# Branch projections of two mixers: three products on split weights, or one plain product on the weights as loaded

## Chip, cores, metric

The kernel runs on all 8 cores of one Trainium2 chip. The time is device microseconds of the slowest core. Engines are named as in the profile: PE is TensorE's matmul side, PEld its weight load, DVE VectorE, ACT ScalarE, POOL GpSimd, SP the queue that issues the DMAs.

## What is computed

One layer of a decoder with three token mixers side by side (a chunked linear attention, GLA; stick-breaking attention, SB; a sparse attention, NSA), their outputs projected, gated and summed, and then an MLP:

```python
h = _rms(x, ln_mix_g[l])
proj = h @ w_in[l]
...
o_gla = _gla(gq, gk, gv, ga, gr, ...)
o_sb = _stick_breaking(sq, sk, sv)
o_nsa = _nsa(nq, nkc, nvc, nks, nvs, nkw, nvw, ngate, ...)
g_a, g_b, g_c = jnp.split(jax.nn.sigmoid(mgate), N_BRANCHES, axis=-1)
merged = (g_a * (o_gla @ w_br_gla[l]) + g_b * (o_sb @ w_br_sb[l])
          + g_c * (o_nsa @ w_br_nsa[l]))
x = x + merged @ w_out[l]
h = _rms(x, ln_mlp_g[l])
x = x + jnp.square(jax.nn.relu(h @ w_up[l])) @ w_down[l]
```

Sequence 1024, width 1024, everything float32. The three branch weights are 512 x 1024 each. The change is about `o_gla @ w_br_gla` and `o_nsa @ w_br_nsa`.

## The kernel before

Each core works on its own 128 tokens (a tile of 128 rows) as queries, and on all tokens as keys and values. The program is a chain of stages, each a block in which every engine has its own list of instructions written out by hand: keys, values and decays; GLA and the compression; the sparse attention; `stick_breaking` (11 steps, 0 to 10); `merge_and_mlp`.

**The weight stream.** All weights pass through one numbered stream of 160 slots. A slot is 256 rows x 512 columns of a weight (512 KB), loaded by one DMA into a stage buffer (`stage`, 24 of them late in the program). `stream_block` writes down the order. Slots 60 to 79 belong to the stick-breaking block: 60 to 71 are three groups of gate columns (`w_mg`; `DURING`), 72 to 75 are `w_br_gla` (`GLA_BR`, two halves of 512 columns with two slots each), 76 to 79 are `w_br_nsa` (`NSA_BR`). Slots 80 to 95 belong to the merge: `w_br_sb` (80, 81), the last gate group (82 to 85; `LATE_MG`), `w_br_sb` (86, 87), `w_out` (88 to 95). From 96 on come `w_up` and `w_down`.

**Split products.** A weight slot is split into a high part and a low part, both in the reduced type fp32r: `high` (line 267, usually ACT) casts the stage into `wh`, `low` (line 279, usually DVE) writes stage minus `wh` into `wl`. The other operand is split the same way (`hH`, `hL`). `product_unit` (line 302) then adds three matmuls for each 128 rows of the weight, high times high, high times low and low times high, each 128x128 by 128x512:

```python
for wt, xt in ((WH, XH), (WH, XL), (WL, XH)):
```

A slot is two such groups of 128 rows: six matmuls. There are seven pairs of `wh`/`wl` buffers, used in turn; a split waits until PE has used the slot that had the pair before (`w_used` counts slots in order).

**Whole products.** A group marked `whole=True` isn't split. `whole_slot` (line 318) multiplies the float32 stage by a float32 operand, one matmul call for each 128 rows, so two calls a slot. Only `w_br_sb` is done so (slots 80, 81, 86, 87), with `oS` as the stationary operand.

**When a stage is free.** `load` (line 250, in SP's list) waits for the stage's earlier slot: if that slot is split, for its low part (`w_low`), if it is whole, for PE's use of it (`w_used`). SP issues in slot order, so one load that waits holds up all behind it.

**Order in stick_breaking.** The table `IN_STEP` says how many slots PE multiplies in each of the 11 steps, `SPLIT_IN_STEP` how many ACT and DVE split in each step; `SPLITS_AHEAD` says how many slots of the next block are split within this one. In steps 8, 9 and 10 PE multiplies the 3, 3 and 2 slots of `GLA_BR` and `NSA_BR`; each step also has the attention's own work, four 128x128 float32 products for the values (line 1991) among it. Lines 1974, 1975, 1983, 1984 sum the softplus terms, whose split halves `sspH`, `sspL` DVE makes at lines 2083 and 2085.

**Operands of the two branches.** GLA's output is turned and kept as `oG`: ACT casts the high part (line 1354), DVE subtracts to the low part (line 1442). NSA's output is kept the same way as `oN`: ACT at line 2059, DVE at line 2104 in step 1 of stick_breaking.

**The merge.** ACT copies `oS` (line 2247), takes the sigmoids of the gates (2250, 2251) and splits slots between; DVE multiplies and sums the three branches (2308, 2303, 2314); PE turns the sum (line 2154), multiplies `w_out` (operand `mH`, `mL`), turns the normed rows (2161), and goes on with the MLP (operands `h2H`, `uH`; it turns the hidden rows at 2207).

Of the kernel before, what the change touches and what calls it, by code (L numbers as in the profile page):

```python
# [13 lines left out]
P = 128  # L14
ALU = mybir.AluOpType
ACT = mybir.ActivationFunctionType
F32 = mybir.dt.float32
# [63 lines left out]
def build(nc, x, w, out):  # L81
    ctx = ExitStack()
    with ctx:
# [278 lines left out]
        GLA_BR, NSA_BR = ([own(tiles(n, g), 2, b + g, None) for g in range(2)] for n, b in (("w_br_gla", 2), ("w_br_nsa", 4)))  # L362
# [10 lines left out]
        SPLITS_AHEAD = {"kv": 1, "gla": 2, "nsa": 5, "sb": 6, "ffn": 0}  # L373
# [106 lines left out]
        oG = (at("oGH", X + 90, [P, 4, P], F32R), at("oGL", X + 92, [P, 4, P], F32R))  # L480
        oN = (at("oNH", X + 45, [P, 4, P], F32R), at("oNL", X + 47, [P, 4, P], F32R))
# [659 lines left out]
        def gla_and_compression(block):  # L1141
# [17 lines left out]
            normed, gated, o_turned, oh, ol, zero_ok = (sem("c_" + n) for n in ("normed", "gated", "o_turned", "oh", "ol", "zero"))  # L1159
# [139 lines left out]
            def _(act):  # L1299
# [54 lines left out]
                act.copy(oG[0][:, :, :].rearrange("p h c -> p (h c)"), bank[4][:, :]).then_inc(oh, 1)  # L1354
# [4 lines left out]
            def _(dve):  # L1359
# [58 lines left out]
                def low_queries(n):  # L1418
# [22 lines left out]
                dve.wait_ge(oh, 1)  # L1441
                dve.tensor_tensor(oG[1][:, :, :].rearrange("p h c -> p (h c)"), bank[4][:, :],
                                  oG[0][:, :, :].rearrange("p h c -> p (h c)").bitcast(F32), ALU.subtract).then_inc(ol, 1)
                low_queries(1)
            return used, ol, q_low
# [3 lines left out]
        def sparse_attention(block, output_low, queries_low):  # L1449
# [100 lines left out]
            def _(pe):  # L1550
                pe.wait_ge(ex_in, 16)

                def scores(u):
                    kind, h = units[u]
                    for n in range(first_piece[u], first_piece[u + 1]):
                        _, a, m = pieces[n]
                        b = bank[SCORES[n % 2]]
                        if n >= 2:
                            pe.wait_ge(added, n - 1)
                        if kind == "cmp":  # L1560
                            pe.wait_ge(output_low, 1)
                            pe.wait_ge(queries_low, 2)
                            pe.matmul(b[:, :], identb[:, :], with_dim(cmpmaskb[:, :], 1, NH), start=True, stop=True)
                            for h in range(NH):
                                dst = b[:, h * 64:(h + 1) * 64]
                                pe.matmul(dst, qS[:, h, :], kcH[:, :], start=False, stop=True, skip_group_check=True)
                                last = pe.matmul(dst, qS[:, h, :], kcL[:, :], start=False, stop=True, skip_group_check=True)
                            last.then_inc(scores_full, 1)
                            continue
                        br = 1 if kind == "win" else 0  # L1570
                        dst, cols = b[:, 0:m * P], slice(a * P, (a + m) * P)
                        pe.matmul(dst, qS[:, h, :], kH[br][:, cols], start=True, stop=False)  # L1572
                        if kind == "slc":
                            if n == first_piece[u]:
                                pe.wait_ge(qp_ok, 1 + h // (NH // 2))
                            last = pe.matmul(dst, qP[:, h % (NH // 2), :], kL[0][0:64 + NSEL, cols], start=False, stop=True)  # L1576
                        else:
                            last = pe.matmul(dst, qS[:, h, :], kL[1][:, cols], start=False, stop=a != 0)
                        if kind == "win" and a == 0:
                            last = pe.matmul(dst, identb[:, :], windowb[:, :], start=False, stop=True)  # L1580
                        last.then_inc(scores_full, 1)
# [331 lines left out]
        def stick_breaking(block, sparse_turned, z_full, sparse_out):  # L1913
# [10 lines left out]
            fixed, sparse_high, sparse_low = (sem("s_" + n) for n in ("fixed", "sparse_high", "sparse_low"))  # L1924
# [11 lines left out]
            SPLIT_IN_STEP = [2, 1, 1, 1, 1, 1, 1, 2, 3, 4, 4]  # L1936
            mg_steps = [todo[sum(IN_STEP[:n]):sum(IN_STEP[:n + 1])] for n in range(STEPS)]
            splits = list(block_slots("sb", "nsa", SPLITS_AHEAD))
# [26 lines left out]
            def _(pe):  # L1965
# [33 lines left out]
                for s in range(STEPS):  # L1999
# [6 lines left out]
                    if s == 3:  # L2006
                        pe.wait_ge(sparse_low, 1)
                        zero(OUT)
                    if s >= 3:
                        values(s - 3)  # L2010
                    for g, j in mg_steps[s]:
                        if g in branch:
                            pe.wait_ge(size, N)
                            product_slot(pe, g, j, *branch[g])
# [6 lines left out]
            def _(act):  # L2021
# [24 lines left out]
                for s in range(STEPS):  # L2046
# [8 lines left out]
                    if s == 0:  # L2055
# [3 lines left out]
                        act.copy(oN[0][:, :, :].rearrange("p j c -> p (j c)"), sparse_out[:, :]).then_inc(sparse_high, 1)  # L2059
# [8 lines left out]
            def _(dve):  # L2068
# [27 lines left out]
                for s in range(STEPS):  # L2096
# [5 lines left out]
                    if s == 1:  # L2102
                        dve.wait_ge(sparse_high, 1)
                        dve.tensor_tensor(oN[1][:, :, :].rearrange("p j c -> p (j c)"), sparse_out[:, :],
                                          oN[0][:, :, :].rearrange("p j c -> p (j c)").bitcast(F32), ALU.subtract).then_inc(sparse_low, 1)
# [6 lines left out]
        def merge_and_mlp(block, sb_scored, sb_valued, sb_out):  # L2112
# [116 lines left out]
            def _(act):  # L2229
# [22 lines left out]
                split(3)  # L2252
# [40 lines left out]
            def _(dve):  # L2293
# [53 lines left out]
                split(2)  # L2347
                merged_low(0)
                split(2)
# [38 lines left out]
        with nc.Block() as block:  # L2388
            project_keys_values_decays(block)
            used, output_low, queries_low = gla_and_compression(block)  # L2390
            give_back(used)
            sparse = sparse_attention(block, output_low, queries_low)
# [86 lines left out]
```

## Time and profile before

| | |
|---|---|
| median of 3 runs | 515.62 us (515.59 to 517.38) |
| the profiled execution | 514.79 us |
| its span, slowest core (core 7) | 513.0 us; the eight cores 510.6 to 513.0 |
| PE busy | 501.9 us, 98% of the span |
| PEld busy | 411.3 us, 80% |
| DVE busy | 370.9 us, 72% |
| ACT busy | 315.6 us, 62% |
| granted TensorE clock, by core | 0.996 to 1.000 |
| HBM read | 98.79 MB |

The span runs from the first to the last instruction of the core; the execution's time has 1.8 us around it (514.79 less 513.0). Busy shares are of the whole span. A matmul's record in the trace is longer than its share of PE, because successive matmuls overlap in the array: what a matmul costs PE is the distance from one start to the next, which the chain of work gives directly.

### The profile page before, as it was taken

What the parts mean: (1) busy time and instruction counts of PE and PEld (TensorE: products, weight loads), DVE (VectorE), ACT (ScalarE), POOL (GpSimd) and SP (SyncE); (2) the same over time, 40 slices, a digit from 0 to 9 for tenths busy, and PEclk for the clock granted to TensorE, in tenths of its full rate; (3) what the DMA queues carried; (4) which work ended last, traced back from release to release, by engine and by line L of the source; (5) the groups of instructions that cost most, each with busy time, mean ns of one, the idle gap of its engine ahead of it and who ended that gap; (6) DMA issues with size and microseconds to landing.
All of it is one profiled execution on the core that took longest, in us unless ns stands there. A gap on an engine that the chain in (4) does not pass through costs nothing.

```text
span 513.0 us, 6915 instructions; the slowest of 8 cores (510.6 to 513.0 us)
## 1 busy us (share of the span) xinstructions
PE 501.9 (98%) x2553; PEld 411.3 (80%) x2553; DVE 370.9 (72%) x509; ACT 315.6 (62%) x454; POOL 98.3 (19%) x52
## 2 busy tenths in 40 slices
PE   8999999979999999999999999998999999999997
PEld 5998876867888888778888888887987677888885
DVE  3976799777433703837777786769898889998993
ACT  3946896768310232431354458797998669988880
POOL 1000000000003636655543118930000000000000
PEclk9999999989999999999999999999999999999999
DMA  8960746795624221252052219959989999999931
GB/s 240 320 241 1 213 156 209 208 276 178 214 85 106 74 83 42 87 165 67 16 167 80 84 41 231 353 176 302 333 276 309 348 341 333 344 330 336 327 129 41
DMA packets 30461, 100.88 MB, mean 197 GB/s; under 512 B 5643, under 2 KB 5899, under 8 KB 30428
## 3 DMA queue, kind: packets, MB, share of 16 engines
q1 hardware_dynamic: 30428, 100.45, 61.3%
q8 instruction: 20, 0.33, 0.3%
q14 instruction: 13, 0.11, 0.1%
HBM read 98.79 MB, written 0.60 MB: 194 GB/s over the span
## 4 chain that ended last, share of the span: by engine, by line
PE 81%; DVE 7%; ACT 5%; DMA 3%; issue 2%; SPq 0%; ACTq 0%; DVEq 0%
PE bank L302 61%; PE bank L1602 2%; PE bank L1619 2%; DVE wl L279 2%; ACT wh L267 2%; DMA xt<-xt 2%; DMA w<-nsa_wk 2%; PE bank L318 1%; PE bank L1572 1%; PE bank L1202 1%; PE bank L642 1%; PE bank L1576 1%; PE bank L644 1%; PE bank L1909 1%; PE bank L1991 1%
## 5 line engine op out<-in xcount | busy, mean ns | idle before, releaser
L279 DVE TENSOR_TENSOR wl<-stage,wh 128x1024 fp32r<-128x1024 f32 (+1 forms) x127 | 149.6, 1216 | 30.5 <-ACT wh L267 30.0
L267 ACT CAST wh<-stage 128x1024 fp32r<-128x1024 f32 (+1 forms) x140 | 141.8, 1044 | 37.2 <-PE bank L302 37.1
L302 PE MATMUL bank<-wh,hH 128*128 128x512 f32 (+2 forms) x272 | 106.3, 391 | 0.8 <-DVE hL L942 0.4
L302 PE MATMUL bank<-wh,hL 128*128 128x512 f32 (+2 forms) x272 | 103.1, 379 | 0.0
L302 PE MATMUL bank<-wl,hH 128*128 128x512 f32 (+2 forms) x272 | 102.7, 378 | 0.0
L279 POOL TENSOR_TENSOR wl<-stage,wh 128x1024 fp32r<-128x1024 f32 x28 | 67.5, 2423 | 29.0 <-ACT wh L267 27.8
L265 POOL TENSOR_TENSOR wh<-stage,one 128x1024 fp32r<-128x1024 f32 x15 | 28.8, 1917 | 209.4 <-PE bank L302 209.4
L302 PEld LDWEIGHTS bank<-wh,hH 128*128 128x128 f32 x272 | 51.7, 190 | 12.8 <-DVE wl L279 2.6
L302 PEld LDWEIGHTS bank<-wl,hH 128*128 128x128 f32 x272 | 51.5, 189 | 8.9
L302 PEld LDWEIGHTS bank<-wh,hL 128*128 128x128 f32 x272 | 51.6, 190 | 6.6 <-issue 0.2
L302 PE MATMUL bank<-hH,wh 128*128 128x512 f32 x128 | 51.5, 402 | 0.4 <-DVE wl L279 0.4
L302 PE MATMUL bank<-hH,wl 128*128 128x512 f32 x128 | 50.0, 391 | 0.0
L302 PE MATMUL bank<-hL,wh 128*128 128x512 f32 x128 | 50.0, 390 | 0.0
L1724 ACT CAST pT<-bank 128x512 fp32r<-128x512 f32 (+1 forms) x32 | 16.2, 507 | 38.0 <-PE bank L1602 37.9
L302 PEld LDWEIGHTS bank<-hH,wh 128*128 128x128 f32 x128 | 24.0, 188 | 6.0 <-DVE wl L279 0.9
L302 PEld LDWEIGHTS bank<-hH,wl 128*128 128x128 f32 x128 | 24.0, 188 | 5.2
L302 PEld LDWEIGHTS bank<-hL,wh 128*128 128x128 f32 x128 | 24.1, 188 | 4.5
L302 PE MATMUL bank<-wh,h2H 128*128 128x512 f32 x64 | 26.0, 406 | 0.1
L302 PE MATMUL bank<-wl,h2H 128*128 128x512 f32 x64 | 25.1, 392 | 0.0
L302 PE MATMUL bank<-wh,uH 128*128 128x512 f32 x64 | 25.0, 391 | 0.0
L302 PE MATMUL bank<-wh,h2L 128*128 128x512 f32 x64 | 25.0, 390 | 0.0
L302 PE MATMUL bank<-wl,uH 128*128 128x512 f32 x64 | 24.9, 389 | 0.0
(334 smaller groups left out, 869.4 us busy)
## 6 DMA issues: line engine op xcount, KB each, us to landing
stage<-w_up SPq DMA_DIRECT2D x32, 512.0 KB, 17.9
stage<-w_down SPq DMA_DIRECT2D x32, 512.0 KB, 18.6
stage<-w_mg SPq DMA_DIRECT2D x24, 512.0 KB, 7.5
stage<-w_gv SPq DMA_DIRECT2D x8, 512.0 KB, 8.5
stage<-w_gk SPq DMA_DIRECT2D x8, 512.0 KB, 5.6
stage<-w_sk SPq DMA_DIRECT2D x8, 512.0 KB, 3.5
stage<-w_sv SPq DMA_DIRECT2D x8, 512.0 KB, 3.4
table<-bias_rev SPq DMA_DIRECT2D x8, 512.0 KB, 4.9
```

The source lines that it names most:

```text
L265: ins = eng.tensor_tensor(dst, src, with_dim(with_dim(one[:, 0], 1, 2), 2, n), ALU.mult)
L267: ins = eng.copy(dst, src)
L279: eng.tensor_tensor(WL[x_.part][:, :, 0:n], staged(x_), WH[x_.part][:, :, 0:n].bitcast(F32), ALU.subtract).then_inc(w_low[x_.part], 1)
L302: last = pe.matmul(dst, lhs, rhs, start=(j == 0 and n == 0), stop=(j == g.nslots - 1 and n == 5))
L318: last = pe.matmul(bank[b][:, :], x32[:, 2 * j + kk, :], staged(x_)[:, kk, :], start=(j == 0 and kk == 0), stop=(j == g.nslots - 1 and kk ...
L642: pe.matmul(bank[7][:, cols], blkS[i][:, 4 * c + m, :], w1H[n % 2][:, m, :], start=(c == 0 and m == 0), stop=(c == CHUNKS - 1 and m == 3))
L644: last = pe.matmul(bank[7][0:64, cols], blkS[i][:, 4 * c + m, 0:64], w1L[n % 2][:, m, :], start=False, stop=(c == CHUNKS - 1 and m == 3), ...
L1202: last = pe.matmul(bank[7][:, hs], ktok[t % 2][:, hs], gv[:, t, hs], start=False, stop=True, skip_group_check=True)
L1572: pe.matmul(dst, qS[:, h, :], kH[br][:, cols], start=True, stop=False)
L1602: last = pe.transpose(b[:, i * P:(i + 1) * P], sB[u % 2][:, (a + i) * P:(a + i + 1) * P], const("ident"))
L1619: last = pe.matmul(bank[OUT][:, 0:2 * P], kvR[:, t0 + a + i, c0:c0 + 2 * ND], pT[n][:, i, :, :].rearrange("p e c -> p (e c)"), start=(a + ...
L1724: act.copy(pT[half][:, 0:m, 0, :], src).then_inc(t_out, 1)
```

## The change

The four `GLA_BR`/`NSA_BR` groups become whole products, like `w_br_sb`. Their operands `oG`, `oN` are kept as one float32 tile each, so the two subtractions on DVE go and the copies on ACT write float32. The splits of slots 72 to 79 go. The number of slots of the merge block that are split within stick_breaking rises from 6 to 11; of those 11, four (80, 81, 86, 87) are whole, so slots 82 to 85 are joined by 88, 89 and 90, three slots of `w_out`. These three leave the merge's split lists.

```diff
-        GLA_BR, NSA_BR = ([own(tiles(n, g), 2, b + g, None) for g in range(2)] for n, b in (("w_br_gla", 2), ("w_br_nsa", 4)))
+        GLA_BR, NSA_BR = ([Product("N", tiles(n, g), 2, [b + g], [(None, 512)], whole=True) for g in range(2)]
+                           for n, b in (("w_br_gla", 2), ("w_br_nsa", 4)))
...
-        SPLITS_AHEAD = {"kv": 1, "gla": 2, "nsa": 5, "sb": 6, "ffn": 0}
+        SPLITS_AHEAD = {"kv": 1, "gla": 2, "nsa": 5, "sb": 11, "ffn": 0}
...
-        oG = (at("oGH", X + 90, [P, 4, P], F32R), at("oGL", X + 92, [P, 4, P], F32R))
-        oN = (at("oNH", X + 45, [P, 4, P], F32R), at("oNL", X + 47, [P, 4, P], F32R))
+        oG, oN = at("oG", X + 90, [P, 4, P]), at("oN", X + 45, [P, 4, P])
...
-                act.copy(oG[0][:, :, :].rearrange("p h c -> p (h c)"), bank[4][:, :]).then_inc(oh, 1)
+                act.copy(oG[:, :, :].rearrange("p h c -> p (h c)"), bank[4][:, :]).then_inc(o_kept, 1)
...
-                dve.wait_ge(oh, 1)
-                dve.tensor_tensor(oG[1][:, :, :].rearrange("p h c -> p (h c)"), bank[4][:, :],
-                                  oG[0][:, :, :].rearrange("p h c -> p (h c)").bitcast(F32), ALU.subtract).then_inc(ol, 1)
...
-            SPLIT_IN_STEP = [2, 1, 1, 1, 1, 1, 1, 2, 3, 4, 4]
+            SPLIT_IN_STEP = [2, 1, 1, 1, 1, 1, 1, 1, 2, 2, 1]
...
-            splits = list(block_slots("sb", "nsa", SPLITS_AHEAD))
+            splits = [s for s in block_slots("sb", "nsa", SPLITS_AHEAD) if not slots[s].g.whole]
...
-                            product_slot(pe, g, j, *branch[g])
+                            whole_slot(pe, g, j, branch[g])
...
-                    if s == 1:
-                        dve.wait_ge(sparse_high, 1)
-                        dve.tensor_tensor(oN[1][:, :, :].rearrange("p j c -> p (j c)"), sparse_out[:, :],
-                                          oN[0][:, :, :].rearrange("p j c -> p (j c)").bitcast(F32), ALU.subtract).then_inc(sparse_low, 1)
...
-                split(3)
                 merged_high(0)
...
-                split(2)
                 merged_low(0)
-                split(2)
+                split(1)
                 sb_part(1)
```

How PE's list changes, around the values product between steps 8 and 9. Before (line 302 is a split product, line 1991 the values product, `oGH` and `oGL` the operand's parts):

```order
L302 MATMUL bank<-wh_81,oGH 128x512
L302 MATMUL bank<-wh_81,oGL 128x512
L302 MATMUL bank<-wl_82,oGH 128x512
L1991 MATMUL bank<-sa_4074,sv 128x128 x4
L302 MATMUL bank<-wh_83,oGH 128x512
L302 MATMUL bank<-wh_83,oGL 128x512
L302 MATMUL bank<-wl_84,oGH 128x512
```

With the change, steps 8 to 10 (line 318 is a whole product, line 1988 the values product):

```order
L1988 MATMUL bank<-sa_4069,sv 128x128 x4
L318 MATMUL bank<-stage_74,oG 128x512 x2
L318 MATMUL bank<-stage_86,oG 128x512 x2
L318 MATMUL bank<-stage_87,oG 128x512 x2
L1988 MATMUL bank<-sa_4070,sv 128x128 x4
L318 MATMUL bank<-stage_88,oG 128x512 x2
L318 MATMUL bank<-stage_89,oN 128x512 x2
L318 MATMUL bank<-stage_90,oN 128x512 x2
L1988 MATMUL bank<-sa_4071,sv 128x128 x4
```

Each slot was six matmuls and is now two; the order of the slots and of the values products is the same.

DVE's list in the last steps of stick_breaking, up to its first instruction of the merge. Before (line 279 makes a low part, line 2090 subtracts the sums, line 2308 gates the first branch), the five `w_br_gla`/`w_br_nsa` stages still to be split, 88 to 91 and 75, stand before the four of the gates, 63 to 65 and 92:

```order
L2090 TENSOR_TENSOR sa_4075<-sa_4075,bank 128x512
L279 TENSOR_TENSOR wl_84<-stage_88,wh_83 128x1024
L279 TENSOR_TENSOR wl_69<-stage_89,wh_68 128x1024
L279 TENSOR_TENSOR wl_71<-stage_90,wh_70 128x1024
L279 TENSOR_TENSOR wl_73<-stage_91,wh_72 128x1024
L279 TENSOR_TENSOR wl_78<-stage_75,wh_77 128x1024
L279 TENSOR_TENSOR wl_80<-stage_63,wh_79 128x1024
L279 TENSOR_TENSOR wl_82<-stage_64,wh_81 128x1024
L279 TENSOR_TENSOR wl_84<-stage_65,wh_83 128x1024
L279 TENSOR_TENSOR wl_69<-stage_92,wh_68 128x1024
L2292 UNCONDITIONAL_BRANCH
L2308 TENSOR_TENSOR merged<-bank,gates 128x512 x2
```

With the change (stages 93 to 95 hold slots 88 to 90):

```order
L279 TENSOR_TENSOR wl_80<-stage_64,wh_79 128x1024
L2087 TENSOR_TENSOR sa_4071<-sa_4071,bank 128x512
L279 TENSOR_TENSOR wl_82<-stage_65,wh_81 128x1024
L279 TENSOR_TENSOR wl_84<-stage_92,wh_83 128x1024
L279 TENSOR_TENSOR wl_69<-stage_93,wh_68 128x1024
L279 TENSOR_TENSOR wl_71<-stage_94,wh_70 128x1024
L279 TENSOR_TENSOR wl_73<-stage_95,wh_72 128x1024
L2284 UNCONDITIONAL_BRANCH
L2300 TENSOR_TENSOR merged<-bank,gates 128x512 x2
```

After the last subtraction DVE splits five slots in place of nine; the gates' slots have moved forward, and the three slots of `w_out` have come in from the merge.

## Rows read from the trace of the kernel before

**Rows 1.** The page's first part: busy us (share of the span) and instructions.
```profile
PE 501.9 (98%) x2553; PEld 411.3 (80%) x2553; DVE 370.9 (72%) x509; ACT 315.6 (62%) x454; POOL 98.3 (19%) x52
```

**Rows 2.** Busy time by stretch: stretch, length, then busy us of each engine.
```profile
core 7: us, PE busy (x) PEld busy (x) DVE busy (x) ACT busy (x) POOL busy (x), PEclk, DMA share, GB/s
...
340.00:378.00 38.00, 36.02 (x211) 30.85 (x210) 34.74 (x48) 34.36 (x55) 0.00 (x0) 1.00 0.84 270
378.00:420.00 42.00, 41.99 (x187) 31.73 (x187) 37.03 (x41) 32.98 (x37) 0.00 (x0) 1.00 1.00 333
420.00:450.00 30.00, 29.56 (x137) 23.74 (x136) 29.45 (x33) 27.61 (x37) 0.00 (x0) 1.00 1.01 339
450.00:490.00 40.00, 40.00 (x184) 33.11 (x183) 35.98 (x33) 34.17 (x39) 0.00 (x0) 1.00 1.00 331
```

**Rows 3.** The chain that ended last, steps 8 to 10 and merge: start, us, what.
```profile
378.47 0.89 PE bank L1991 x8
379.36 4.10 PE bank L302 x18
...
384.35 4.09 PE bank L302 x18
...
389.33 2.74 PE bank L302 x12
392.07 3.43 PE bank L318 x8
395.50 2.74 PE bank L302 x12
```

**Rows 4.** The whole product's line: durations ns min/median/max, first and last start.
```profile
L318 PE MATMUL bank<-stage,oS x16: 590/593/593, 391.9 to 404.3; 128*128 128x512 f32 x16
```

**Rows 5.** DVE in order of time, steps 1 and 7 to 10: start, us, what.
```profile
353.01 0.68 DVE L2104 TENSOR_TENSOR oNL<-bank,oNH 128x512 fp32r<-128x512 f32 x1
...
380.47 10.30 DVE L279 TENSOR_TENSOR wl<-stage,wh 128x1024 fp32r<-128x1024 f32 x9
392.79 1.29 DVE L2308 TENSOR_TENSOR merged<-bank,gates 128x512 f32<-128x512 f32 x2 [2.02 <-ACT gates L2250]
```

**Rows 6.** ACT in order of time, the merge: start, us, what.
```profile
393.61 2.93 ACT L267 CAST wh<-stage 128x1024 fp32r<-128x1024 f32 x3
398.72 0.59 ACT L2240 CAST mH<-bank 128x512 fp32r<-128x512 f32 x1 [2.18 <-PE bank L2154]
```

**Rows 7.** The chain around the subtraction for NSA's operand (step 1).
```profile
352.40 0.70 DVE sspL L2085
...
353.14 0.50 PE bank L1974
```

**Rows 8.** Waits of 0 to 340 us, GLA's operand: us in total, times, longest.
```profile
DVE oGL L1442 <- ACT oGH L1354: 2.7, 1, 2.7
```

**Rows 9.** The chain in the same stretch (the subtraction runs at 225.7).
```profile
225.06 1.02 PE bank L1268 x8
226.07 4.33 PE bank L302 x18
```

**Rows 10.** Weight loads: issue and landing of slot 91 and of the last ones.
```profile
L250 SPq DMA_DIRECT2D stage<-w_out x1: 328/328/328, 375.3 to 375.3; - x1
...
DMA to landing us min/median/max: 7.8/7.8/7.8
...
L250 SPq DMA_DIRECT2D stage<-w_down x11: 578/1222/3456, 461.4 to 476.8; - x11
...
DMA to landing us min/median/max: 18.5/19.4/19.9
```

**Rows 11.** ACT in order of time: its last cast of a weight.
```profile
500.36 1.05 ACT L267 CAST wh<-stage 128x1024 fp32r<-128x1024 f32 x1 [0.30 <-PE bank L302]
```

**Rows 12.** Waits from 410 us to the end, ACT's casts: us in total, times, longest.
```profile
ACT wh L267 <- PE bank L302: 5.5, 17, 0.6
```

**Rows 13.** SP in order of time: the loads of the first branch weight.
```profile
344.08 2.13 SPq L250 DMA_DIRECT2D stage<-w_br_gla  x4
```

More of the change, by code:

```diff
@@ L1158, in gla_and_compression @@
                                         "o", "o_out", "osq"))
-            normed, gated, o_turned, oh, ol, zero_ok = (sem("c_" + n) for n in ("normed", "gated", "o_turned", "oh", "ol", "zero"))
+            normed, gated, o_turned, o_kept, zero_ok = (sem("c_" + n) for n in ("normed", "gated", "o_turned", "o_kept", "zero"))
             w2_in = sem("c_w2_in")
@@ L1440, in _, with sparse_attention @@
                 low_queries(0)
-                dve.wait_ge(oh, 1)
-                dve.tensor_tensor(oG[1][:, :, :].rearrange("p h c -> p (h c)"), bank[4][:, :],
-                                  oG[0][:, :, :].rearrange("p h c -> p (h c)").bitcast(F32), ALU.subtract).then_inc(ol, 1)
                 low_queries(1)
-            return used, ol, q_low
-        def sparse_attention(block, output_low, queries_low):
+            return used, o_kept, q_low
+        def sparse_attention(block, output_kept, queries_low):
             sB = [at(f"sB{i}", x, [P, S]) for i, x in enumerate((X + 53, X + 83))]
@@ L1560, in scores @@
                         if kind == "cmp":
-                            pe.wait_ge(output_low, 1)
+                            pe.wait_ge(output_kept, 1)
                             pe.wait_ge(queries_low, 2)
@@ L1923, in stick_breaking @@
             N = NT
-            fixed, sparse_high, sparse_low = (sem("s_" + n) for n in ("fixed", "sparse_high", "sparse_low"))
+            fixed, sparse_kept = (sem("s_" + n) for n in ("fixed", "sparse_kept"))
             zs_ok, size, ex, ln, spr, spm, spl_ok, c_full, rest, arg, argm, prob, pv = (
@@ L2006, in _ @@
                     if s == 3:
-                        pe.wait_ge(sparse_low, 1)
+                        pe.wait_ge(sparse_kept, 1)
                         zero(OUT)
@@ L2058, in _ @@
                         act.wait_ge(sparse_turned, 1)
-                        act.copy(oN[0][:, :, :].rearrange("p j c -> p (j c)"), sparse_out[:, :]).then_inc(sparse_high, 1)
+                        act.copy(oN[:, :, :].rearrange("p j c -> p (j c)"), sparse_out[:, :]).then_inc(sparse_kept, 1)
                         b = wait_bank(act, EARLY[1], 0)
@@ L2389, in build @@
             project_keys_values_decays(block)
-            used, output_low, queries_low = gla_and_compression(block)
+            used, output_kept, queries_low = gla_and_compression(block)
             give_back(used)
-            sparse = sparse_attention(block, output_low, queries_low)
+            sparse = sparse_attention(block, output_kept, queries_low)
             stick = stick_breaking(block, *sparse)
```

## The prediction

> **What bounds the kernel now.** I read the page's busy times first [rows 1]: PE is busy for 98% of the span, DVE for 72%, ACT for 62%. That is an average, so I took busy time by stretch next [rows 2]. From 378 to 420 us, the stretch that holds the products that change, PE is busy for 41.99 of 42.00 us, at a granted clock of 1.00 (2.4 GHz). Before it, from 340 to 378, PE idles 38.00 - 36.02 = 1.98 us; after it 30.00 - 29.56 = 0.44 us up to 450, and nothing up to 490. The chain of waits [rows 3] says the same by instruction: from 378.47 on it is PE and only PE, 0.89 us of values, 18 split matmuls in 4.10, values, 18 in 4.09, values, 12 in 2.74, the first two whole slots in 3.43, and on. In that stretch a microsecond of work added to PE is a microsecond of the kernel, and one taken from DVE or ACT is nothing, unless PE waits for them somewhere later.
>
> **PE: eight slots change their form.** A split slot is six matmuls: 2.74 / 12 = 0.228 us each [rows 3], 1.37 us a slot. The eight slots of w_br_gla and w_br_nsa are 18 + 18 + 12 = 48 matmuls and take 4.10 + 4.09 + 2.74 = **10.93 us** on the chain. A whole slot is priced by slots 80 and 81, the same shapes in the same place: 3.43 us for the two [rows 3], 1.715 a slot. This includes the change from one form to the other and back, since the distance runs from the last split matmul to the next one. The trace has 16 records for the 8 calls of this line [rows 4], two for each call; their 0.59 us are not the price, as they overlap. Eight slots take 8 x 1.715 = **13.72 us**. PE gets 13.72 - 10.93 = **+2.79 us**, or 0.17 for each of 16 calls.
>
> One call stands at 857 ns (3.43 / 4), three split matmuls at 684 ns: so dropping the split makes PE's part a quarter dearer. The Trainium skill (FP8 and Floating Point Precision, TensorE Precision Notes) says that a true fp32 product takes four passes of the array, and that the reduced type is read in one piece. Counted in passes at the row's 228 ns, the change would add 16 x 0.228 = 3.65 us, an estimate from that page and the row; the row's own 857 ns are four passes of 214, so its count agrees and its sum is too high.
>
> **DVE and ACT: what they lose.** Eight slots are no longer split, three of w_out come in. After the last subtraction DVE has nine low parts in a row, 10.30 us, which end at 390.77, and then waits 2.02 us for ACT's gates [rows 5]. Five stay. That takes some 4.6 us off DVE there (4 x 1.14, from 10.30 / 9), off no path: the chain has no DVE from 378.47 on to the merge [rows 3]. The three slots of w_out are three casts of ACT, 2.93 us from 393.61, and after them ACT waits 2.18 us for PE to turn the merged rows [rows 6]. Taking them away lengthens that wait. I cost all of this at nothing; the cover is PE's own stretch to 420, and if it were gone I would have some 4 us of gain to give back.
>
> DVE also loses two subtractions of 0.69 us. The one for NSA's operand runs at 353.01, after the low part at 352.40 that PE waits for and gets at 353.14 [rows 5, 7]: it stands behind the critical one, and the next things PE needs of DVE come after 12 split matmuls. The one for GLA's operand waits 2.7 us for ACT [rows 8], while PE runs without a gap [rows 9]; that wait goes, and nothing was behind it on the chain. For each I take 0, between 0 and a gain of 0.7.
>
> **SP and the stages.** The stages of slots 72 to 79 were free when DVE had split them, and are now free only when PE has multiplied them. The first is held for slot 91, whose load is issued at 375.3 [rows 10]. With the change it waits for the end of slot 72, 379.36 + 1.72 = 381.1, so it goes 5.8 us later; the loads behind it in SP's list, 92 to 97, wait too, by 4 to 6 us. The queue has room for that. Slot 91 lands 7.8 us after issue and is cast behind the wait at 398.7 [rows 6, 10]; it would land near 389. In the MLP the last loads are issued by 476.8 and land at most 19.9 us later, at 496.7, and the last cast is at 500.36 [rows 10, 11]: 3.6 us to spare, and 6.4 with PE 2.8 later. No cast of ACT waited for a load from 410 us on, only for PE [rows 12]. Delay of the loads up to 6.4 us thus costs 0. The step that is worst is 5.8, and most of that is made up as DMA is not full before 378 (share 0.84, [rows 2]).
>
> **Waits.** PE now waits for the load of a slot in place of its low part. The first of those loads are issued from 344.08 on [rows 13], 35 us ahead of their use at 379.36. What is queued behind this wait is all of PE's list, so a miss would be paid in full; I see none.
>
> **The sum.** +2.79 - 0 - 0 + 0 = +2.79 us. Against the profiled execution, 514.79 + 2.79 = 517.58. The median of the runs, 515.62, stands 0.83 above that execution, so the median becomes **518.4 us**, 0.54% slower. What a measurement here can tell from no change is about 0.5%, 2.58 us: the forecast lies just beyond it.
>
> **Rivals.**
>
> *1. Part is paid back (0.21).* PE has 0.44 us of idle after 420 [rows 2], which ACT and DVE cause, and a few tenths of stretched distances, and 1.98 us before 378. For: both engines have less to do. Against: from slot 91 on, the lists of splits are the same as before and wait for the same slots, and before step 7 only the subtraction goes. Paid back would be 0.3 to 1.4 us (0.7 for the subtraction, 0.44, and 0.3): +1.4 to +2.5, 517.0 to 518.1.
>
> *2. DVE sets the pace, and the time falls (0.05).* The place is steps 0 to 10: if the low parts, not PE, end the steps, their removal shortens them. The price is bounded by the nine low parts, 10.30 us for eight slots of PE in 10.93; without four of them the stretch would give back up to 4.6, and with the 1.98 us of idle before it up to 6.6. It decides from the point at which more than 2.79 comes back; at the most the time is 515.6 + 2.8 - 6.6 = 511.8. Against: PE's matmuls stand at 0.228 us without a gap, and DVE is done 1.3 us before PE [rows 3, 5].
>
> *3. The loads come late (0.06).* SP's list is held at slots 91 to 101, and DMA, full from 378 to 490 [rows 2], can't catch up. At worst the whole stretch from 382 to 390 moves nothing, 8 us, of which 6.4 is covered: +1.6, or 520.0. Against: slot 91 landed 7.8 us after its issue, the last ones 19 us after theirs [rows 10], so the queue near 380 is short and has time to fill again.
>
> *4. A whole pass more for each call (0.04).* If a whole slot behind the values product costs more than one behind split matmuls, up to the 228 ns of a split matmul a call, the sum is +3.65 and the time 519.3. The page of the skill named above would read so; the row speaks against it.
>
> *5. PE takes no more than before (0.04).* If the overlap that the records show [rows 4] hides the difference, the time stays at 515.6. Against: the chain's distances count no overlap.
>
> **How the numbers follow.** The forecast has 0.60; of it 0.50 lies beyond 2.58 us, since the row's price is good to some hundredths but the median of a few runs only to some tenths. Slower by over 0.5%: 0.50 + 0.06 + 0.04 = 0.60. Within 0.5%: 0.10 + 0.21 + 0.04 = 0.35. Faster: rival 2, 0.05. The range takes in the forecast, rival 1 and rival 4, and goes up to 519.6 for the spread of the runs above the median; below it ends at 516.8, rival 1's end less the same tenths.
>
> **What would show it.** In the profile after: the chain in steps 8 to 10 with 6, 6 and 4 calls of line 318 in 5.15, 5.15 and 3.43 us, no wait of PE between; the first w_br_sb slot 2.8 us later than 392.07, and everything behind it later by the same; DVE and ACT idle for longer before the gates and before the turned rows; the load of slot 91 issued near 381; no cast of ACT that waits for a load. It is wrong if the first w_br_sb slot starts less than 2.5 us later, or if PE idles less than before between 340 and 378, or if a cast waits for a DMA.

## The result, and the profile after

The change took 518.31 us (median of 9 runs), the kernel before, run beside it, 516.99 (9 runs). The ratio is 1.0041, with a 95% interval of 1.0026 to 1.0056: **slower by 2.1 us, 1.3 to 2.9**. The medians are of all nine runs; ratios, here and below, take in only the runs in which no die had a lower clock, six of nine on either side here. The forecast was 518.4 us and +0.54%. The size fits, but the middle of the interval lies inside the half per cent that the prediction calls no change, where it had given 0.35 and not 0.60. That the time comes within 0.1 us of the forecast is luck: the kernel before came out 1.4 us above the 515.62 that the forecast starts from, and the step somewhat smaller.

The profiled execution took 519.21 us; its slowest core is core 6. First the page: the span, then busy us (share of the span) and instructions of each engine.

```profile
span 517.4 us, 6853 instructions; the slowest of 8 cores (513.1 to 517.4 us)
PE 505.3 (98%) x2533; PEld 409.1 (79%) x2537; DVE 361.1 (70%) x499; ACT 308.0 (60%) x446; POOL 98.2 (19%) x52
```

Beside [rows 1] PE is 3.4 us busier with 20 instructions fewer, DVE 9.8 us less busy, ACT 7.6. The work went from two engines that had time to the one that had none. (The two pages show different cores, so the 3.4 us are not the price of the change; that is read from the chain.) The chain of waits, steps 7 to 10 and the merge (start, us, what):

```profile
379.93 0.89 PE bank L1988 x8
380.82 5.15 PE bank L318 x12
385.98 0.89 PE bank L1988 x8
386.87 5.15 PE bank L318 x12
392.02 0.89 PE bank L1988 x8
392.91 6.87 PE bank L318 x16
399.78 2.75 PE bank L302 x12
```

A call of line 318 has two records, so x12 are six calls. The 18 split matmuls in 4.10 us of [rows 3] have become six calls in 5.15; the 6.87 hold step 10's four calls and the first four with `w_br_sb`, two times 3.43. The eight slots take 5.15 + 5.15 + 3.43 = 13.73 us, against 10.93 before and 13.72 in the prediction. Nothing but PE stands in the chain here. Busy time by stretch (columns as in [rows 2]):

```profile
340.00:378.00 38.00, 36.18 (x219) 31.48 (x218) 33.23 (x46) 34.33 (x54) 0.00 (x0) 1.00 0.84 267
378.00:420.00 42.00, 41.88 (x159) 26.53 (x157) 25.41 (x30) 23.09 (x28) 0.00 (x0) 1.00 0.92 294
420.00:450.00 30.00, 29.55 (x134) 23.33 (x133) 29.30 (x34) 27.55 (x35) 0.00 (x0) 1.00 1.00 332
450.00:490.00 40.00, 40.00 (x185) 33.14 (x184) 36.01 (x33) 34.61 (x40) 0.00 (x0) 1.00 0.99 329
```

From 378 to 420 DVE does 25.41 us of work in place of 37.03, ACT 23.09 in place of 32.98. PE idles 1.82 us ahead of 378 (1.98 before) and 0.45 from 420 to 450 (0.44 before): what the other engines were spared came back to PE nowhere in these stretches.

The prediction names less idle between 340 and 378 as a sign that it is wrong, and 1.82 is less than 1.98. But this core is 1.5 us late, so the two stretches don't hold the same work. From the first score product of the block to the first product that changes it is, before and with the change:

```profile
339.10:379.36 40.26, 38.28 (x229) 32.96 (x228) 36.52 (x50) 36.62 (x58) 0.00 (x0) 1.00 0.84 277
```

```profile
340.60:380.82 40.22, 38.29 (x229) 32.97 (x228) 36.02 (x50) 36.55 (x58) 0.00 (x0) 1.00 0.86 279
```

PE idles 1.98 us before and 1.93 with the change: the sign is not there beyond 0.05 us. Where the spared time of the others went, the waits from 378 to 518 us say (us in total, times, longest):

```profile
DVE merged L2300 <- ACT gates L2243: 9.8, 1, 9.8
...
ACT oS L2240 <- PE bank L1988: 8.0, 1, 8.0
ACT wh L267 <- PE bank L302: 6.8, 18, 1.4
...
ACT mH L2233 <- PE bank L2147: 6.4, 2, 5.7
```

DVE waits 9.8 us for the gates, 2.02 before [rows 5], ACT 5.7 for the turned rows, 2.18 before [rows 6]. ACT's casts wait for PE alone, as in [rows 12]. Last the loads, two of SP's groups with first and last issue, the landing times of the second stretch, and ACT's casts from 480 us on:

```profile
L250 SPq DMA_DIRECT2D stage<-w_out x3: 328/328/431, 382.6 to 384.7; - x3
...
L250 SPq DMA_DIRECT2D stage<-w_down x16: 525/1394/3938, 452.6 to 483.0; - x16
...
DMA to landing us min/median/max: 18.4/19.5/20.5
...
L267 ACT CAST wh<-stage x18: 1032/1053/1059, 480.1 to 504.6; 128x1024 fp32r<-128x1024 f32 x18
```

Slot 91 is issued at 382.6: slot 72 ends at 380.82 + 1.72 = 382.5 on this core. The last load is issued at 483.0 and lands by 503.5, and the last cast is at 504.6. Of the 3.6 us to spare, 1.1 are left.

**A distance that the scatter does not touch.** The cores of one execution are up to 4 us apart before the changed code begins, so in the time of the slowest core a step of 2.8 us is blurred. I therefore took in every kernel, core by core, the distance from the block's first score product to the first product with `w_br_sb`, and from there to the end of the span. Rows of one line: durations ns, first and last start. The kernel before (with [rows 4]), then the change:

```profile
L1909 PE MATMUL bank<-sqT,sk x64: 270/275/328, 339.1 to 371.4; 128*128 128x128 f32 x64
```

```profile
L1906 PE MATMUL bank<-sqT,sk x64: 270/275/328, 340.6 to 372.9; 128*128 128x128 f32 x64
L318 PE MATMUL bank<-stage,oS x16: 590/592/592, 396.2 to 408.6; 128*128 128x512 f32 x16
```

391.9 - 339.1 = 52.8 before, 396.2 - 340.6 = 55.6 after. Over the eight cores it is 52.8 to 52.9 before and 55.6 to 55.7 after: **+2.8 us on every core**. From there to the end it is 121.1 to 121.2 before, 121.0 to 121.5 after. The first score product starts at 336.7 to 339.1 before and at 336.5 to 340.6 after. Most of that spread arises near 100 us, ahead of all that the change touches (runs 9 to 12).

A small part does not. From the last turn of the sparse branch's queries (line 1268, first and last start below) to the first score product it is 339.1 - 225.8 = 113.3 us before and 340.6 - 227.5 = 113.1 with the change; over the eight cores 113.2 to 113.3 and 113.0 to 113.1:

```profile
L1268 PE MATMUL bank<-cst,nq x16: 272/273/324, 220.5 to 225.8; 128*64 128x128 f32 x16
```

```profile
L1268 PE MATMUL bank<-cst,nq x16: 272/273/324, 222.3 to 227.5; 128*64 128x128 f32 x16
```

The 0.2 us lie in one place of the sparse attention whose instructions are the same in both kernels, before and with the change:

```profile
286.89 0.63 PE L1602 MATMUL bank<-cst,sB 128*128 128x128 f32 x4 [0.21 <-issue]
```

```profile
288.34 0.63 PE L1599 MATMUL bank<-cst,sB 128*128 128x128 f32 x4
```

The kernels that keep the subtraction for GLA's operand (before, runs 3, 9, 10 and 12) have 113.2 to 113.3, those without it (the change, runs 1, 2, 4 to 8 and 11) 112.9 to 113.1. Why PE starts there sooner is not shown. Inside a core the change thus costs 2.8 us in the block, less 0.2 ahead of it: about **2.6 us**.

### The profile page after: what moved, and what is told of

Read it like the earlier page. It is cut to its first block, busy times and chain, and to the rows that moved or that the text cites. A ratio compares the mean times of both kernels' runs of the same rounds, so it can differ in the third digit from the quotient of the medians.

```text
span 517.4 us, 6853 instructions; the slowest of 8 cores (513.1 to 517.4 us)
## 1 busy us (share of the span) xinstructions
PE 505.3 (98%) x2533; PEld 409.1 (79%) x2537; DVE 361.1 (70%) x499; ACT 308.0 (60%) x446; POOL 98.2 (19%) x52
## 4 chain that ended last, share of the span: by engine, by line
PE 82%; DVE 7%; ACT 5%; DMA 3%; issue 2%; SPq 0%; ACTq 0%; DVEq 0%
PE bank L302 60%; PE bank L318 4%; PE bank L1616 2%; PE bank L1599 2%; DVE wl L279 2%; ACT wh L267 2%; DMA w<-nsa_wk 2%; DMA xt<-xt 2%; PE bank L1569 1%; PE bank L1202 1%; PE bank L642 1%; PE bank L1573 1%; PE bank L644 1%; PE bank L1906 1%; PE bank L1988 1%
## 5 line engine op out<-in xcount | busy, mean ns | idle before, releaser
L279 DVE TENSOR_TENSOR wl<-stage,wh 128x1024 fp32r<-128x1024 f32 (+1 forms) x119 | 140.4, 1215 | 32.5 <-ACT wh L267 31.9
L267 ACT CAST wh<-stage 128x1024 fp32r<-128x1024 f32 (+1 forms) x132 | 134.1, 1044 | 38.7 <-PE bank L302 38.5
```

The lines of the kernel that those rows point to most:

```text
L267: ins = eng.copy(dst, src)
L279: eng.tensor_tensor(WL[x_.part][:, :, 0:n], staged(x_), WH[x_.part][:, :, 0:n].bitcast(F32), ALU.subtract).then_inc(w_low[x_.part], 1)
```

## The experiments

Theory A: PE's price of eight whole slots is the whole effect. Rival B: something else in the change (the stages held longer, the splits further ahead, the lighter DVE) gives or takes a part. Runs 1 to 4 share one chip, and so do 5 to 8 and 9 to 11; each is compared with the kernel before on its own chip.

**1. The change, with three matmuls for each call.** The operands of the eight slots are others that are at hand, so the products with `w_br_gla` and `w_br_nsa` are left out; stages, waits and splits are those of the change.

```diff
-                            whole_slot(pe, g, j, branch[g])
+                            three_on_hand(pe, g, j)
...
+            for n in range(6):
+                last = pe.matmul(bank[b][:, :], hH[:, OWN, n, :], hH[:, OWN, 0:4, :], start=(j == 0 and n == 0),
+                                 stop=(j == g.nslots - 1 and n == 5))
```

> The changed kernel, with each whole product of the two branches replaced by three fp32r matmuls of 128x512 on a tile that is at hand (hH of the core's own tokens), so that PE has the matmuls of before and DVE, ACT and SP have the work and the waits of the change. It leaves out the products with w_br_gla and w_br_nsa. Measured from the first score product of stick-breaking to the first w_br_sb product, which is 52.8 us before and 55.6 to 55.7 in the change, on each of the eight cores. Theory A (PE's price is the whole change, the rest costs nothing): 52.8, and the time of before within 0.3%. Rival B (the freed engines give something back, 0.7 us, which would explain the measured +2.1 beside the forecast +2.8): 52.1. Rival C (the later loads or the wait for a stage cost something): over 52.9.

515.05 us against 515.14, ratio 0.9997 (0.9988 to 1.0006). The first score product and the first `w_br_sb` product on its slowest core:

```profile
L1917 PE MATMUL bank<-sqT,sk x64: 270/275/328, 339.3 to 371.6; 128*128 128x128 f32 x64
L318 PE MATMUL bank<-stage,oS x16: 590/592/593, 392.1 to 404.5; 128*128 128x512 f32 x16
```

The distances are 52.8 to 52.9 and 120.9 to 121.4 over the cores. With PE's old time, all the rest of the change costs nothing in the block and behind it and gives nothing there; the 0.2 us ahead of the block remain (112.9 to 113.1). That is theory A.

**2. Only `w_br_gla` plain.** The change for `GLA_BR` and `oG` alone; `w_br_nsa` stays split.

```diff
-        GLA_BR, NSA_BR = ([own(tiles(n, g), 2, b + g, None) for g in range(2)] for n, b in (("w_br_gla", 2), ("w_br_nsa", 4)))
+        GLA_BR = [Product("N", tiles("w_br_gla", g), 2, [2 + g], [(None, 512)], whole=True) for g in range(2)]
+        NSA_BR = [own(tiles("w_br_nsa", g), 2, 4 + g, None) for g in range(2)]
```

> The kernel before, with only w_br_gla as a whole product; w_br_nsa stays split, six slots of the merge ahead as before. Theory A: half of the price, 52.8 + 4 x (1.715 - 1.366) = 54.2 us from first score to first w_br_sb product, +1.4 us or 0.27% in the time. Rival (a fixed cost at the change of form, or a gain that needs both): 53.2 or less, or 55.0 or more.

516.61 us, ratio 1.0018 (1.0006 to 1.0030), about +0.9 us. The profile of this run, its first score product and the first `w_br_sb` product:

```profile
L1907 PE MATMUL bank<-sqT,sk x64: 270/275/328, 339.6 to 372.0; 128*128 128x128 f32 x64
L318 PE MATMUL bank<-stage,oS x16: 590/592/592, 393.9 to 406.2; 128*128 128x512 f32 x16
```

54.3 here, 54.2 to 54.3 on all cores: half the slots, half the price (1.4). With the 0.2 that it too gains ahead of the block (113.0 there) that is 1.2 us inside a core.

**3. The other way: `w_br_sb` split too.** On top of the kernel before, with `oS` kept in two parts and GpSimd splitting slots 84 and 85.

```diff
-        SB_BR = [Product("N", tiles("w_br_sb", g), 2, [b], [(None, 512)], whole=True) for g, b in ((0, 0), (1, 7))]
+        SB_BR = [own(tiles("w_br_sb", g), 2, b, None) for g, b in ((0, 0), (1, 7))]
...
+            @block.gpsimd
+            def _(pool):
+                for s in pool_splits:
+                    high(pool, s)
+                    low(pool, s)
...
-                    whole_slot(pe, SB_BR[0], j, oS)
+                    product_slot(pe, SB_BR[0], j, *oS)
```

> The opposite edit, from the kernel before: w_br_sb split as well, its operand oS in two parts. ACT and DVE split slots 80 and 81 within stick-breaking, GpSimd splits 82 and 83's successors 84 and 85, ACT and DVE the rest in the merge. Theory A: PE loses 4 x 0.349 = 1.4 us; if every split is there in time, the stretch from the first w_br_sb product to the end falls from 121.1 to 119.7 and the time by 0.27%. Rival: the new low part of oS, the extra lows on DVE, or GpSimd beside DVE make PE wait, and 0.5 to 2 us come back: 120.2 to 121.7.

517.31 us, ratio 1.0036 (1.0023 to 1.0049): slower, and outside both expectations. From the first `oS` product to the end it takes 122.8 us, 1.7 more than before, where PE's work alone would make it 1.4 less: 3.1 us were lost. PE waited 1.2 us for DVE's `mL`, 0.4 for `merged` and 0.2 for a low part that GpSimd itself makes; the rest lies in longer distances around these waits. POOL and DVE in order of time, on the slowest core, show a part of what held DVE up:

```profile
389.80 3.90 POOL L265 TENSOR_TENSOR wh<-stage,one 128x1024 fp32r<-128x1024 f32 x1 [51.35 <-PE bank L302]
...
396.14 2.35 POOL L265 TENSOR_TENSOR wh<-stage,one 128x1024 fp32r<-128x1024 f32 x1
398.57 2.72 POOL L279 TENSOR_TENSOR wl<-stage,wh 128x1024 fp32r<-128x1024 f32 x1
```

```profile
396.77 0.69 DVE L2311 TENSOR_TENSOR mtmp<-bank,gates 128x512 f32<-128x512 f32 x1
397.50 1.54 DVE L2322 TENSOR_TENSOR merged<-merged,mtmp 128x512 f32<-128x512 f32 x1
398.96 0.68 DVE L2311 TENSOR_TENSOR mtmp<-bank,gates 128x512 f32<-128x512 f32 x1
399.67 2.17 DVE L2322 TENSOR_TENSOR merged<-merged,mtmp 128x512 f32<-128x512 f32 x1
...
407.61 0.69 DVE L2322 TENSOR_TENSOR merged<-merged,mtmp 128x512 f32<-128x512 f32 x1
```

Before, DVE had slack here; in this run it works without a pause from 394 to 419 us. The same addition takes 0.69 us alone and 1.54 and 2.17 beside POOL. Both end some 0.55 us after POOL's instruction does: 396.14 + 2.35 = 398.49 and the first ends at 399.04; 398.57 + 2.72 = 401.29 and the second ends at 401.84. So they don't run slowly, they wait until POOL is done. The multiplication with one input in a PSUM bank, at 396.77 and 398.96, takes its 0.68 us beside the same POOL instructions. And POOL's first, 3.90 us against 1.92 of its like in the kernel before, runs while DVE ends a row of low parts. The Trainium skill (SBUF — State Buffer, SBUF: two separate sides) says that a DVE operation with two SBUF inputs and a GpSimd operation that reads SBUF take turns at a shared pair of ports, whole instructions at a time; the trace agrees, with these numbers. The two additions lost 0.85 and 1.48 us, 2.3 together. But DVE also has more low parts to make in the merge than before, and the one for `oS`; no run splits the same slots without GpSimd, so how the 3.1 us divide between the two stays open.

**4. The change once more**, on the chip of runs 1 to 3, with nothing edited.

> The changed kernel once more, beside the others on one chip. Theory A: 55.6 us from first score to first w_br_sb product on each core, as before, and +2.8 us (0.54%) in the time, with the scatter of the stretch ahead of stick-breaking (336.5 to 340.6 us by core and run) laid over it. Rival (the true step is smaller, about 2.1): the ratio stays at 1.004 and some core shows less than 55.4.

517.93 us, ratio 1.0047 (1.0035 to 1.0059); about +2.4 us; distances 55.6 to 55.7 and 121.0 to 121.2, and no core under 55.6, as theory A has it. Beside run 1 on the same chip: 1.0047 / 0.9997 = 1.0050, 2.6 us for PE's part by itself.

**5. The change without the three slots ahead.**

```diff
-        SPLITS_AHEAD = {"kv": 1, "gla": 2, "nsa": 5, "sb": 11, "ffn": 0}
+        SPLITS_AHEAD = {"kv": 1, "gla": 2, "nsa": 5, "sb": 6, "ffn": 0}
...
-            SPLIT_IN_STEP = [2, 1, 1, 1, 1, 1, 1, 1, 2, 2, 1]
+            SPLIT_IN_STEP = [2, 1, 1, 1, 1, 1, 1, 1, 1, 1, 0]
```

> The changed kernel with the three slots of w_out split in the merge again, as before (six slots ahead in place of eleven). Theory A (the three casts lie in ACT's wait for the turned rows): 55.6 us from first score to first w_br_sb product, 121.1 to 121.4 from there to the end, as in the change. Rival (the three slots are what keeps the merge dense once the stretch is longer): 121.6 or more from there to the end.

517.39 us in its one run, distances 55.6 to 55.7 and 121.0 to 121.3, as with the change. The second half of the edit, splitting `w_out` earlier, is worth nothing here.

**6 and 7. How much room DVE has.** The change, with 12 or 24 additions of 128x512 on DVE after the splits of step 10.

```diff
+                link = chain_of(dve, "s_extra")
+                for _ in range(24):
+                    link(dve.tensor_tensor(extra[:, :], const("window"), const("window"), ALU.add))
```

> The changed kernel with twelve idle additions (128x512, about 0.7 us each, 8.5 us in all) on DVE behind its last low part of stick-breaking, where the change left it idle for 9.8 us. Theory A: nothing moves, 55.6 and 121.1 to 121.4 us. Rival (DVE's freed time is worth something to PE): over 121.6 from the first w_br_sb product to the end.

> The same with twenty-four additions, about 17 us. Theory A, from the change's timeline: DVE would start on the gates at 386.6 + 17 = 403.6 in place of 396.4, and the sum of the first half (4.0 us of gating behind it with what it waits for) is there near 407.6, while PE wants it at 402.5: PE waits 4 to 5.5 us, so 125 to 127 from the first w_br_sb product to the end. This tells how much cover there is: 9.8 us and about 1 more.

With 12 (8.67 us of DVE) nothing moves: 55.6 to 55.7 and 121.0 to 121.3 on cores 0, 1, 4 and 5. The other four were granted 0.943 of the clock; there both distances are longer, 63.0 and 134.7 to 135.2, so the time of that execution (536.13) says nothing of the additions. With 24 the time is 525.53, and the second distance grows to 128.8 to 130.2, 7.7 to 9 us more, where 4 to 6 were expected. On core 6 the wait of PE and the chain after it, then the busy time around it:

```profile
PE bank L2151 <- DVE merged L2310: 5.8, 1, 5.8
...
406.05 1.12 PE bank L2151 x4
407.17 3.57 PE bank L302 x12
...
404.00:408.00 4.00, 1.95 (x7) 1.76 (x8) 3.40 (x6) 0.80 (x2) 0.00 (x0) 0.68 1.00 335
```

PE waits 5.8 us. After that the four turns take 1.12 us and not 0.44, twelve split matmuls 3.57 and not 2.74: 1.5 us more, at a granted clock of 0.68 in that stretch. Those two make 7.3, of 7.7 on this core. On core 1 PE waited the same 5.8 us and was then granted 0.50 from 404 to 408, and the distance is 130.2. So the expectation had the wait about right and left the clock out. The lightened DVE has over 8.7 us to spare, and less than the 17.38 us that the 24 additions take.

**8. `w_out` plain too.** Eight more slots, in the merge.

```diff
-        WO = [own(tiles("w_out", g), 4, 2 + g, None) for g in range(2)]
+        WO = [Product("N", tiles("w_out", g), 4, [2 + g], [(None, 512)], whole=True) for g in range(2)]
...
-                    product_slot(pe, WO[g], j, mH, mL)
+                    whole_slot(pe, WO[g], j, mW)
```

> The changed kernel with w_out as a whole product too (eight more slots, operand kept in one float32 tile, one subtraction on DVE less for each half, the splits of w_up taken up earlier). Theory A: +8 x 0.349 = 2.8 us in the stretch from the first w_br_sb product to the end, less at most the 0.44 us that PE idles from 420 on and a few tenths of stretched distances: 121.2 + 2.0 to 2.8 = 123.2 to 124.0, time 0.4 to 0.55% over the change. Rival (freed ACT and DVE time is worth most right ahead of the stretch where ACT is on the chain): 122.5 or less.

Ratio 1.0093 (1.0069 to 1.0117) to the kernel before. The first distance is 55.6, the second 123.2 to 123.4, some 2.2 us longer. By PE's price for eight slots it would be 2.8, so about 0.6 us came back, though PE waited 0.7 us for ACT (`u`) in place of 0.3. Where the change sits, next to nothing came back. That the casts and low parts of `w_out` stand nearer to PE's path is the likely reason; no run here separates them.

**9 to 12. Where the scatter comes from, and a faster kernel.** The traces show PE waiting shortly after 100 us for the last of four chunks of `nsa_wk`, and the cores part there. In the profile of the change, the slowest core (6): its wait, its busy time by stretch and its 24 split matmuls:

```profile
PE bank L642 <- DVE w1L L1065: 2.9, 1, 2.9
...
100.00:105.00 5.00, 3.08 (x18) 2.38 (x16) 2.02 (x3) 1.83 (x3) 0.00 (x0) 1.00 0.97 249
105.00:110.00 5.00, 4.06 (x14) 3.58 (x15) 4.90 (x8) 5.00 (x8) 0.00 (x0) 0.53 0.91 298
...
108.02 7.48 PE bank L302 x24
```

and the fastest (4), the same places:

```profile
PE bank L642 <- DVE w1L L1065: 0.8, 1, 0.8
...
105.00:110.00 5.00, 5.00 (x26) 4.08 (x25) 4.83 (x10) 4.51 (x7) 0.00 (x0) 1.00 1.00 312
...
105.78 5.68 PE bank L302 x24
```

Core 6 loses 2.1 us more in the wait and 1.8 at the lower clock. In the kernel before, all eight cores wait there, 1.4 to 2.6 us. ACT and DVE have the split of the next slot, 20, queued behind that chunk, so I moved it ahead, and PE's use of chunks 3 and 4 behind slot 20:

```diff
-                    if g is NQ and j == 2:
+                    if g is GV[1] and j == 3:
                         hidden(2)
                         hidden(3)
...
+                high(act, 20)
                 first_layer_high(2)
                 first_layer_high(3)
-                high(act, 20)
...
+                low(dve, 20)
                 first_layer_low(2)
                 first_layer_low(3)
-                low(dve, 20)
```

> The kernel before, with two chunks of the compressed keys' first layer (the third and fourth, w1H and w1L of nsa_wk) taken one large slot later: PE multiplies them after the last w_gv slot and not ahead of it, and ACT and DVE split that slot ahead of them. In the kernel before PE is busy 2.54 to 3.56 us of the 5 us from 100 to 105 us (cores 0, 3 and 6) since these chunks' load lands near 103 us; in one profile of the change core 6 waits 2.9 us there and then runs at a granted clock of 0.53 for 5 us. Theory (this wait and the clock after it are lost time on every core, and nothing behind absorbs it): the wait goes, 1.4 to 2.5 us on each core, and up to 3 us more on a core whose clock fell: 512.0 to 514.0 us beside 515.6, ratio 0.993 to 0.997, and the first product of the sparse branch's scores starts at 334 to 336 us on all cores in place of 336 to 340. Rival (the wait moves to a later slot's split or load, between 108 and 125 us): ratio 0.999 to 1.001, the first score product where it was.

Run 10 moves only the fourth chunk:

> As the run before this one, but only the fourth chunk is moved behind the large slot; the third stays where it was. Theory: the third chunk lands near 99 us on the core shown, so only the fourth's wait counts and this gives as much: ratio 0.993 to 0.997. Rival: on some cores the third chunk is late too (two waits on cores 2, 5 and 6 of the kernel before), and the slowest core keeps 0.5 to 1 us: ratio 0.996 to 0.999.

Run 11 is run 9 and the change together:

> The change, with both chunks moved as in the first run of this call. Theory (the price of the change is PE's 2.8 us on every core, and only the scatter between cores that arises near 100 us blurs it in the slowest core's time): 2.5 to 2.8 us above the first run of this call, ratio of the two 1.0049 to 1.0055; against the kernel before 0.998 to 1.002; 55.6 us from the first score product to the first product with w_br_sb. Rival (part of the price is given back late): under 2.0 us above the first run, ratio under 1.004.

On the chip of these three, cores 0 to 3 were granted 0.96 of the clock in every kernel, so I give medians without an interval: before 526.74, run 9 525.33, run 10 525.50, run 11 527.51. Run 9 over before is 0.997, at the edge of its theory's range; run 10 over before is 0.998, which falls to its rival; run 11 over run 9 is 1.0042 (2.2 us), between its two expectations. At this clock none of the three ratios settles much. The distance is 52.8 to 52.9 in run 9 and 55.6 to 55.7 in run 11 on cores 4 to 7, 53.2 to 53.5 and 56.4 to 56.5 on the cores with less clock: again the whole price. In run 9 PE no longer waits from 100 to 105, but from 110 to 120 core 4 is busy all the time and still granted only 0.81. Run 12 is the same kernel on another chip.

> The kernel of e9 once more, on whatever chip it comes to: in e9's call the four cores of one die ran at a granted clock of 0.96, in the kernel before too (medians 526.7 and 525.3 us, 1.4 us apart, against 1.4 to 2.5 expected per core and 1.6 to 3.6 in the slowest core's time). In e9's trace PE waits no longer from 100 to 105 us, but on cores 4, 6 and 7 it is granted 0.81 of its clock from 110 to 120 us. Theory (the clock falls there whether PE waits or not, and takes back a part of the gain): ratio 0.996 to 0.998 here too, 0.81 granted somewhere between 100 and 125 us on at least two cores. Rival (that fall belongs to that chip): clock 1.00 on all cores there, ratio 0.993 to 0.996.

**511.50 us against 515.03, ratio 0.9933 (0.9919 to 0.9946).** The theory written ahead of it falls and the rival holds: the clock is 1.00 on all eight cores from 95 to 125 us. The span, the busy time of core 7, and the first score product of the slowest core:

```profile
span 509.5 us, 6911 instructions; the slowest of 8 cores (507.4 to 509.5 us)
...
100.00:105.00 5.00, 5.00 (x24) 3.95 (x23) 4.49 (x5) 4.27 (x6) 0.00 (x0) 1.00 0.99 361
...
L1909 PE MATMUL bank<-sqT,sk x64: 270/275/328, 335.6 to 367.9; 128*128 128x128 f32 x64
```

Core 7 was busy for 2.91 us of those five before. The block now begins at 333.6 to 335.6 us on the eight cores, against 336.7 to 339.1: the slowest 3.5 us sooner, all of the gain, and the cores 2.0 us apart in place of 2.4. Three cores still wait 1.1 to 1.5 us for the split of a later slot (core 1, one of the two slowest, already between 100 and 105), so something is left there.

## Why the prediction came out as it did

- **What bounds the kernel.** Right. Twelve additions on DVE moved nothing, three slots fewer ahead moved nothing; one kind of work on PE moved every core by its own length.
- **PE, +2.79 us.** Right, by the chain (13.73 against 10.93) and by +2.8 in the block on each of eight cores; run 1 takes it away and the time with it, run 2 halves it. Rival 5, no price at all, is out with that. A call stays at 5.15 / 6 = 858 ns behind a values product too, so rival 4, a pass more for each call, is out: it would have made 56.5 of the distance. The Trainium skill's count of four passes (FP8 and Floating Point Precision, TensorE Precision Notes) agrees with the row only if a pass is taken at 214 ns; at the split matmul's 228 it is 0.9 us too much.
- **DVE and ACT at nothing.** Right: the freed time is in two waits, 9.8 and 5.7 us, and run 6 put 8.67 us of work back on DVE without effect. Rival 2, that DVE sets the pace, is out.
- **The two subtractions at nothing.** Not quite. The one for NSA's operand was worth nothing: run 1 leaves it out and its 52.8 to 52.9 are those of before. But every kernel without the one for GLA's operand reaches the block 0.2 us sooner (112.9 to 113.1 us against 113.2 to 113.3). The term was put at 0 between 0 and 0.7; it is 0.2, and what passes it on to PE, 60 us later, is not shown.
- **SP and the stages.** Right in effect. Slot 91 was issued at 382.6, not 381.1: 5.8 us later, as forecast, and 1.5 more because this core is late from before the block. The prediction went on that most of the 5.8 us are made up. They were not: the last load went 6.2 us later (476.8 to 483.0), 4.7 without the core's own 1.5. No cast waited, so rival 3 is out, but the room shrank from 3.6 to 1.1 us. The bound of 6.4 was used up to a good part, not idle caution.
- **The sum, and rival 1.** +2.79 in the block, +2.8 found there, and 0.2 back ahead of it. Of rival 1 (0.3 to 1.4 paid back) only these 0.2 occurred: PE idles after 420 as it did.
- **The step that missed is the split of the chances.** I laid 0.50 of the forecast's 0.60 beyond 2.58 us, because the row's price was exact. But the sum left out the 0.2, the forecast lay 0.2 us over that line, and the time is that of the slowest of eight cores, whose starts at the block scatter by 2.4 to 4.1 us. The step inside a core is 2.6 us, on the line itself; the measured steps in the slowest core's time were 2.1 and 2.4 us with intervals of 1.3 to 2.9 and 1.8 to 3.0, on either side of the line. An even split would have been what the row and the spread of the runs (515.59 to 517.38) allowed.

## What to carry to other kernels

Where PE is busy without a gap, price a change of form by the distance between starts in the chain, not by the instruction count or the records' length: here 16 calls replaced 48 and cost 2.8 us more. What other engines are freed of is worth only the waits of PE that they cause, and those can be counted beforehand to some tenths. Measure a small step by a distance inside each core; and look for the wait that parts the cores, as it was worth more than the change.

## What I had not expected of the hardware

- After PE had waited, it was granted less clock on some cores: 0.53 and then 0.79 after 2.9 us (the change, core 6), 0.68 after 5.8 us (run 7). The wait alone doesn't decide it. In the kernel before, core 0 waited 2.5 us in the same place and stayed at 1.00; in the change three cores of eight fell, to 0.53, 0.66 and 0.66. And in run 9 core 4 fell to 0.81 with PE busy throughout. What decides it is not settled here.
- DVE additions with two SBUF inputs stood still while POOL worked (0.69 us became 2.17), those with one input in PSUM didn't. In run 3, a plan with 1.4 us less of PE work, that went with a loss of about 1.9 us; its share in it is open.
